# Input projection of a two-layer decoder trunk in three column sweeps, with seven products for eight on pairs of row tiles

**Trace summary.** One profiled execution on the slowest core, in us unless ns is written; L12 is line 12 of the kernel. 1 busy time (PEld: TensorE's weight loads), 2 busy tenths in 40 slices (PEclk: granted clock), 3 DMA queues, 4 the chain that ended last, 5 costly groups with the idle time before them and its releaser, 6 DMA issues. The chain is left out here.

```text
span 1886.0 us, 28719 instructions
## 1 busy us (share of the span) xinstructions
PE 1780.4 (94%) x10972; PEld 964.5 (51%) x10972; DVE 732.2 (39%) x1993; ACT 537.8 (29%) x1330; POOL 344.0 (18%) x368
## 2 busy tenths in 40 slices
PE   9999998999999999999999999989998998999992
PEld 5555555766645533333455555566775554333331
DVE  0212115666667622221321221266667565221224
ACT  2221216666612211111121121266664222111110
POOL 0433422030100011111122332310201001111110
PEclk9999999999999999999999999999999999999996
DMA  7001001102171499999761110102032526999998
GB/s 310 24 23 45 11 23 40 56 26 87 64 285 62 174 401 424 424 423 413 282 233 45 45 56 1 56 13 63 19 119 96 226 84 260 415 424 424 420 396 321
DMA packets 83543, 344.74 MB, mean 183 GB/s; under 512 B 14737, under 2 KB 26961, under 8 KB 57297
## 3 DMA queue, kind: packets, MB, share of 16 engines
q1 hardware_dynamic: 67568, 294.11, 39.6%
q0 software_dynamic: 11520, 33.57, 4.5%
q10 hardware_dynamic: 4320, 15.23, 2.2%
HBM read 313.34 MB, written 37.91 MB: 186 GB/s over the span
## 5 line engine op out<-in xcount | busy, mean ns | idle before, releaser
L428 PE MATMUL banks<-r_win,r_tile 128*128 128x384 f32 (+3 forms) x1536 | 523.4, 500 | 1.1 <-DMA r_win<-in_w_in_chunks 1.1
L428 PEld LDWEIGHTS banks<-r_win,r_tile 128*128 128x128 f32 x1536 | 289.9, 190 | 217.4 <-issue 54.1
L1969 PE MATMUL banks<-r_win,r_proj 128*32 128x512 f32 (+1 forms) x1104 | 200.7, 599 | 8.3 <-DMA r_proj<-in_w 3.7
L1150 ACT ACTIVATE r_win<-r_win 128x256 f32<-128x256 f32 (+7 forms) x256 | 177.2, 695 | 27.9 <-DVE r_win L1230 19.4
L1969 PE MATMUL banks<-r_proj 128*32 128x512 f32 (+1 forms) x608 | 157.1, 597 | 0.0
L1044 PE MATMUL banks<-r_win 64*128 64x512 f32 (+3 forms) x704 | 133.9, 499 | 21.1 <-DVE r_win L1210 11.9
L1055 PE MATMUL banks<-fixed,r_win 128*128 128x128 f32 x984 | 132.5, 280 | 2.4 <-ACT r_win L1158 2.4
L2465 DVE SCALAR_TENSOR_TENSOR r_proj<-banks,rs,r_proj 128x256 f32<-128x256 f32 x40 | 19.3, 483 | 290.3 <-ACT r_proj L2090 290.3
L1055 PEld LDWEIGHTS banks<-fixed,r_win 128*128 128x128 f32 x984 | 106.1, 141 | 45.6 <-issue 35.1
L504 ACT ACTIVATE r_proj<-banks,rx 128x384 f32<-128x384 f32 (+1 forms) x80 | 48.0, 601 | 278.1 <-PE banks L428 278.1
L1072 PE MATMUL banks<-r_win,r_proj 128*64 128x128 f32 x1968 | 126.6, 277 | 0.0
(11 more groups left out here) (256 smaller groups left out, 2428.2 us busy)
## 6 DMA issues: line engine op xcount, KB each, us to landing
r_win<-in_w SPq DMA_DIRECT2D x87, 1024.0 KB, 19.1
r_proj<-in_w SPq DMA_DIRECT2D x54, 1024.0 KB, 23.8
r_tile<-in_w SPq DMA_DIRECT2D x35, 1024.0 KB, 19.6
extra<-in_w SPq DMA_DIRECT2D x16, 1024.0 KB, 17.9
r_win<-in_w_in_chunks SPq DMA_DIRECT2D x6, 1536.0 KB, 15.3
r_proj<-in_w_o SPq DMA_DIRECT2D x2, 4096.0 KB, 13.8
residual<-r_tile ACTq DMA_DIRECT2D x16, 512.0 KB, 5.9
r_tile<-residual SPq DMA_DIRECT2D x16, 512.0 KB, 7.2
```

What stands on the lines that cost most here:

```text
L428: mm = pe.matmul(bk[b][:, 0:CHUNKS[c]], uT[j][:, k, :], w_ch[c][:, k, :], start=(k == 0), stop=(k == KT - 1))
L1150: nc.scalar.activation(p, p, ACT.Exp, bias=top, scale=-1.0, accum_out=den[:, x, it.j, it.qb:it.qb + 1]).then_inc(g.ex.sem, 1)
L1969: mm = pe.matmul(bk[2 + j][at, 0:2 * F].rearrange("p (c n) -> p c n", c=2), xT[j][:, k, at], w13[c][:, :, k, :], start=(k == 0), stop=(k = ...
```

**Old kernel.**

| | value |
|---|---|
| median of 3 runs | 1889.12 us (1887.34 to 1890.3) |
| span of the profiled execution | 1886.0 us |
| TensorE matmul busy | 1780.4 us, 94% |
| VectorE busy | 732.2 us, 39% |
| ScalarE busy | 537.8 us, 29% |
| GpSimd busy | 344.0 us, 18% |
| projection's matmuls (L428), both layers | 523.4 us in 1536 instructions |

**Computes.**

```python
D_MODEL, SEQ, DEPTH = 1024, 1024, 2
IN_SPLITS = (192, 128, 32, 768, 768, 4, 256, 256)   # sum 2404

def hybrid_layer(x, norm1_g, w_in, ...):
    u = rmsnorm(x, norm1_g)
    proj = u @ w_in
    cq, ckv, kr, pb, pc, fg, pdq, pdkv = jnp.split(proj, offs, axis=-1)
    qa = (rmsnorm(cq, mla_gcq) @ mla_wuq)      # mixer A, from the latents
    kva = (rmsnorm(ckv, mla_gckv) @ mla_wukv)
    ...                                        # RMS norm and rope per head
    oa = causal_block_attention(qa, ka, va)
    ob = dilated_attention(...pb...)           # mixer B
    oc = causal_block_attention(...pc..., cum) # mixer C, cum from fg
    od, _ = banded_attention(...pdq, pdkv...)  # mixer D
    h = x + concatenate([oa, ob, oc, od]) @ w_o
    return h + hierarchical_moe(rmsnorm(h, norm2_g), ...)
```

**Modification.** The 2404 columns become three sweeps of 768, 868 and 768 columns (mixer B; mixer D with the latents and the forget gates; mixer C), and each sweep goes over all eight tiles, so the turned rows of all tiles stay on chip. A unit is one sweep of one pair of tiles. The first unit is computed plainly, tile by tile, in two halves of the columns. Each of the other eleven takes the pair and the two column halves as a 2 x 2 block product over two halves of the inner dimension, with seven products of four blocks instead of eight. The sums of rows and of weights that this needs are made by VectorE (the weights' of the first sweep by GpSimd), and VectorE adds the seven products into four places in SBUF, from which ScalarE copies the scaled results. In layer 1 the rows of all tiles are added, turned and scaled during the first sweep. Latents are expanded and mixer A's heads treated during the third sweep. The weights come in four quarters a sweep.

```diff
-CHUNKS = (352, 384, 384, 384, 388, 512)
+SWEEPS = (384, 434, 384)
...
+        if layer > 0:
             for t in range(NT):
                 j = t % 2
...
+                sp.wait_ge(g.xa.sem, g.xa.at(layer - 1, 2 * (t + 1)))
+                sp.dma_start(s.out_f[t * P:(t + 1) * P], x_t[t]).then_inc(g.xs[j].sem, 16)
+                if t + 2 < NT:
+                    sp.wait_ge(g.x_sq.sem, g.x_sq.at(layer, t + 1))
                     load_y(sp, s, g, t + 2)
+                    if t >= 2:
+                        sp.wait_ge(g.xT.sem, g.xT.at(layer - 1, t + 1))
+                        sp.wait_ge(g.xs[j].sem, g.xs[j].at(layer - 1, 16 * (t // 2 + 1)))
+                    sp.dma_start(x_t[t + 2], s.h_dram[(t + 2) * P:(t + 3) * P]).then_inc(g.x[j].sem, 16)
+                if t in (1, 3):
+                    load_w_in(sp, s, g, layer, 1, (B11, B21) if t == 1 else (B12, B22))
...
+        def first_unit():
+            plain(0, 0, 0, half, 0)
+            plain(0, 0, half, KT, 0)
+            plain(0, 1, 0, half, 2)
             if layer > 0:
...
+                transpose_x(1)
+            plain(0, 1, half, KT, 2)
+            plain(1, 0, 0, half, 1)
+            plain(1, 0, half, KT, 1)
+            if layer > 0:
+                transpose_x(2)
+            plain(1, 1, 0, half, 5)
+            plain(1, 1, half, KT, 5)
+            if layer > 0:
+                transpose_x(3)
+
+        def product(unit, n):
+            sweep, p = divmod(unit, PAIRS_)
+            cols = SWEEPS[sweep]
+            t1, t2, n4 = sums(sweep)
+            a, b = 2 * p, 2 * p + 1
+
+            def whole(m):
+                return m.rearrange("p (k n) -> p k n", k=half)
+
+            rows, weights = (
+                (uT[a][:, 0:half], w_quarter(s, sweep, B11)), (whole(s2), whole(t2)),
+                (uT[a][:, half:KT], w_quarter(s, sweep, B21)), (whole(s3), w_quarter(s, sweep, B12)),
+                (whole(s1), whole(t1)), (uT[b][:, half:KT], whole(n4)), (whole(s4), w_quarter(s, sweep, B22)))[n]
+            bank = (PRODUCTS * (unit - 1) + n) % 3
+            if unit == 1 and n < 3:
+                pe.wait_ge(g.oa.sem, g.oa.at(layer, (1, 3, 2)[n]))
+            elif n == 3:
+                pe.wait_ge(g.fc.sem, g.fc.at(layer, unit))
             else:
...
+                read_by = SUMS_OUT * (unit - 1) + (-2, -1, 0, 0, 1, 2, 3)[n]
+                pe.wait_ge(g.us.sem, g.us.at(layer, read_by))
+            if n == 0:
+                if p == 0:
+                    pe.wait_ge(g.w_later.sem, g.w_later.at(layer, 64 * sweep))
+                if sweep == 0:
+                    pe.wait_ge(g.uT.sem, g.uT.at(layer, 2 * (2 * p + 2)))
+            if n in (1, 3, 6):
+                pe.wait_ge(g.ss.sem, g.ss.at(layer, 4 * (unit - 1) + {1: 2, 3: 3, 6: 4}[n]))
+            if n in (1, 3):
+                pe.wait_ge(g.ts.sem, g.ts.at(layer, 4 * sweep + {1: 2, 3: 4}[n]))
+            for k in range(half):
+                mm = pe.matmul(bk[bank][:, 0:cols], rows[:, k, :], weights[:, k, :], start=(k == 0),
+                               stop=(k == half - 1))
+            mm.then_inc(g.pp.sem, 1)
...
+        first_unit()
+        for unit in range(1, UNITS):
+            sweep, p = divmod(unit, PAIRS_)
+            nexts = (2 * p + 2, 2 * p + 3) if sweep == 0 and layer > 0 and p + 1 < PAIRS_ else ()
+            product(unit, 0)
+            if sweep == 2:
+                transpose_latents(2 * p)
+            product(unit, 1)
+            if sweep == 2:
+                transpose_latents(2 * p + 1)
+            product(unit, 2)
+            if nexts:
+                transpose_x(nexts[0])
+            if sweep == 2:
+                expand_latents(2 * p)
+            product(unit, 3)
+            product(unit, 4)
+            if nexts:
+                transpose_x(nexts[1])
+            if sweep == 2:
+                expand_latents(2 * p + 1)
+            product(unit, 5)
+            product(unit, 6)
+
+    @block.scalar
+    def _(act):
...
+            c11, c12, c21, c22 = aside(sweep)
+            nexts = (2 * p + 2, 2 * p + 3) if sweep == 0 and p + 1 < PAIRS_ else ()
+            act.wait_ge(g.pp.sem, g.pp.at(layer, products_to(unit, 1)))
+            act.wait_ge(g.oa.sem, g.oa.at(layer, 4 * (unit - 1) + 1))
+            nc.scalar.activation(c11, bk[PRODUCTS * (unit - 1) % 3][:, 0:cols], ACT.Copy).then_inc(g.fc.sem, 1)
+            if sweep == 2:
+                latents_out(2 * p)
+                latents_out(2 * p + 1)
+            if unit > 2 * PAIRS_:
+                head_roots(group_of[0, p - 1])
+            act.wait_ge(g.us.sem, g.us.at(layer, SUMS_OUT * (unit - 1) + 2))
+            if sweep == 0:
+                act.wait_ge(g.x_r.sem, g.x_r.at(layer, 2 * p + 2))
+            quarter_out(sweep, 0, 2 * p, c11)
+            if nexts:
+                square_x(nexts[0])
+            if unit <= 2 * PAIRS_:
+                head_roots(unit - 1)
+            act.wait_ge(g.us.sem, g.us.at(layer, SUMS_OUT * (unit - 1) + 5))
+            quarter_out(sweep, 1, 2 * p + 1, c22)
+            if unit > 2 * PAIRS_:
+                head_roots(group_of[2, p - 1])
+            act.wait_ge(g.us.sem, g.us.at(layer, SUMS_OUT * (unit - 1) + 6))
+            quarter_out(sweep, 0, 2 * p + 1, c21)
+            if nexts:
+                square_x(nexts[1])
+            act.wait_ge(g.us.sem, g.us.at(layer, SUMS_OUT * (unit - 1) + 7))
+            quarter_out(sweep, 1, 2 * p, c12)
+            if sweep == 1:
...
+        def weight_sum(sweep, n):
+
+            t1, t2, n4 = sums(sweep)
+            to, a, b = ((t1, flat_quarter(sweep, B12), flat_quarter(sweep, B11)),
+                        (t2, flat_quarter(sweep, B22), t1), (n4, flat_quarter(sweep, B21), t2))[n]
+            if n == 0:
+                dve.wait_ge(g.w_later.sem, g.w_later.at(layer, 64 * sweep))
+                if sweep == 2:
+                    dve.wait_ge(g.pp.sem, g.pp.at(layer, products_to(PAIRS_ - 1, 7)))
+            else:
+                dve.wait_ge(g.ts.sem, g.ts.at(layer, 4 * sweep + n))
+            v.tensor_tensor(to, a, b, ALU.subtract).then_inc(g.ts.sem, 1)
...
+        def row_sum(unit, n):
+
+            p = unit % PAIRS_
+            a, b = u_turned(s, 2 * p), u_turned(s, 2 * p + 1)
+            h = half * P
+            to, x, y, op = ((s1, b[:, 0:h], b[:, h:2 * h], ALU.add), (s2, s1, a[:, 0:h], ALU.subtract),
+                            (s3, a[:, 0:h], b[:, 0:h], ALU.subtract), (s4, a[:, h:2 * h], s2, ALU.subtract))[n]
+            if n == 0 and unit < PAIRS_:
+                dve.wait_ge(g.uT.sem, g.uT.at(layer, 2 * (2 * p + 2)))
+            if unit > 1:
+                dve.wait_ge(g.pp.sem, g.pp.at(layer, products_to(unit - 1, (5, 2, 4, 7)[n])))
+            if n in (1, 3):
+                dve.wait_ge(g.ss.sem, g.ss.at(layer, 4 * (unit - 1) + (1, 2)[n // 2]))
...
+            def product_sum(n):
+                to, a, product, earlier = ((c12, c11, 1, 0), (c11, c11, 2, 0), (c21, c12, 3, 1), (c12, c12, 4, 3),
+                                           (c22, c21, 4, 3), (c21, c21, 5, 5), (c12, c12, 6, 4))[n]
+                bank = bk[(PRODUCTS * (unit - 1) + product) % 3]
+                dve.wait_ge(g.pp.sem, g.pp.at(layer, products_to(unit, product + 1)))
+                if n == 0:
+                    dve.wait_ge(g.fc.sem, g.fc.at(layer, unit))
+                    dve.wait_ge(g.oa.sem, g.oa.at(layer, 4 * unit))
+                if earlier:
+                    dve.wait_ge(g.us.sem, g.us.at(layer, SUMS_OUT * (unit - 1) + earlier))
+                v.tensor_tensor(to, a, bank[:, 0:cols], ALU.add).then_inc(g.us.sem, 1)
+
+            if nexts and layer > 0:
+                add_rows(nexts[0])
+            product_sum(0)
+            if nexts and layer > 0:
+                add_rows(nexts[1])
+            product_sum(1)
+            if sweep == 2:
+                expanded_out(2 * p)
+            if unit <= 2 * PAIRS_:
+                sum_squares(unit - 1)
+            product_sum(2)
+            if nexts:
+                evac_x(nexts[0])
+            if unit > 2 * PAIRS_:
+                sum_squares(group_of[2, p - 1])
+            product_sum(3)
+            product_sum(4)
+            head_scales(unit - 1 if unit <= 2 * PAIRS_ else group_of[0, p - 1])
+            if nexts:
+                evac_x(nexts[1])
+            if sweep == 2:
+                expanded_out(2 * p + 1)
+            if unit + 1 < UNITS:
+                row_sum(unit + 1, 0)
+                row_sum(unit + 1, 1)
+            product_sum(5)
+            if unit + 1 < UNITS:
+                row_sum(unit + 1, 2)
+            product_sum(6)
+            if unit + 1 < UNITS:
+                row_sum(unit + 1, 3)
+            if unit > 2 * PAIRS_:
+                head_scales(group_of[2, p - 1])
+            if sweep == 2:
+                sum_squares(group_of[0, p])
+            for t in nexts:
+                root_x(t)
+            if PAIRS_ < unit <= 2 * PAIRS_:
```

(168 more changed lines are left out.)

642 lines of the change are left out of this document (317 added, 325 removed).

**Outcome.** Change in run time: -2.3%.

The changed kernel took 1844.74 us (median of 4 runs, 1841.56 to 1848.09); the kernel before took 1888.5 us beside it. The ratio is 0.9766, with a 95% interval of 0.975 to 0.9782: 43.8 us faster. The forecast was 1835 us.

The account below looks back on a forecast made before the run. The prediction took TensorE to bound the projection: 64 us of matmuls removed, less some 10 us of waits, of which a shorter start returns 1 or 2, a net gain of about 54 us. It forecast 1835 us, range 1822 to 1856.

Parts of the forecast that it names:

- That TensorE bounds the projection and removed products shorten it: Projection, both layers: four forms fill 263.5 of roughly 275 us in layer 0, so removing matmuls shortens the span.
- Nearly one for one: Projection, both layers: each microsecond of matmuls taken away on TensorE shortens the span by almost as much.
- The size of the removed work, 64 us: Projection matmuls: one product in eight gone from eleven of twelve units, 231.5 us for 263.5, 32 us a layer.
- About 10 us of waits in the projection: TensorE waiting in the projection: 3 to 6 us in layer 0, 5 to 8 us in layer 1.
- the ring of three banks: PSUM banks in the projection: freed only when VectorE has added the product; three cover two products or about 5 us.
- much stands in one VectorE queue: Projection: weight sums, layer 1's added rows and waits on GpSimd's squares share the queue of the product sums; no separate size.
- rows that came late for a sweep of some 75 us: Layer 1's first sweep: all rows must arrive within some 75 us where there were 270; part of 5 to 8 us.
- the forecast's other side: Projection: nearly every unit waits about 3 us for VectorE, ScalarE and GpSimd; 22 units, 66 us, about 1892 us; slower 0.03.
- 12 to 14 us a unit: VectorE's estimated work per projection unit, with reductions and evacuations, against 18 to 21 us of matmuls; hidden on average.
- The shorter start, 1 or 2 us: Start of the kernel: a shorter start gives back 1 or 2 us of some 10 us of waits.
- That nothing behind the projection changes: Stages after the projection: the forecast's sum had no term for them, neither gain nor loss.
- the 54 forecast: Whole kernel: net gain of about 54 us, from 64 us removed less waits, with the shorter start.

**Why the prediction was right in its direction and 10 us too low.**

**That TensorE bounds the projection and removed products shorten it: right.** This is the main cause of the 43.8 us. The changed three-sweep kernel with all products put back to eight took 1884.59 us, the changed one 1844.74 us: 39.9 us come from seven products for eight. The other 4 us come from the new order, since that eight-product kernel stands at 0.9983 (0.9972 to 0.9994) of the kernel before. "Nearly one for one" was too much: 39.9 us came of 59.5 us of removed work.

**The size of the removed work, 64 us: too large, it is 59.5 us.** The prediction divided the busy time of a group by its count and took the kernel before by its four groups' sum, 263.5 us. Groups on TensorE overlap by the drain of their last matmul (a block lasts 3.08 us and the next starts after 2.92), so sums of busy time contain tails twice. From start to start the 384-column instruction costs 0.3225 us and the 434-column one 0.3646 us, and by that measure the removed work is 29.7 us a layer. This is 4.5 of the 10 us.

**About 10 us of waits in the projection (3 to 6 us in layer 0, 5 to 8 in layer 1): right in size, the reasons right in part.** Measured inside the two stages were 4.7 us in layer 0 and 6.1 us in layer 1, where the kernel before had none and 1.1 us; with eight products the same sweeps had none in layer 0 and 2.2 us in layer 1. Against that kernel the two stages lost 11.4 of the 59.5 us. The waits do not come from the ring of three banks in the second and third sweep: with 0.55 to 0.61 us a sum VectorE waited for TensorE before nearly all of them, and from 90 to 260.5 us TensorE was busy without a gap. They come from the first sweep, and there the prediction's point that much stands in one VectorE queue holds.

- In layer 0, 3.1 us: four row sums queued behind two reciprocals that waited for ScalarE. With the row sums put first the kernel took 1839.59 us, 5.1 us less; this wait and 0.6 us less idle time in layer 1 explain 3.7 of them.
- In layer 0, 1.6 us, which the prediction did not have: VectorE's two scalings of turned rows took 2.20 and 3.91 us beside GpSimd's long weight sums, and 0.69 us each in the two kernels without these sums. The wait of TensorE for them is 0.9 to 2.1 us in the five kernels with these sums and is missing in the other two.
- In layer 1, rows that came late for a sweep of some 75 us, as the prediction said, and in the longest wait (2.9 us) product sums and reductions ahead of a scaling as well. Issuing the second sweep's weights later changed nothing that could be measured (1843.89 us). 1.5 us of these waits are there with eight products too.

With eight products in the first sweep alone the kernel took 1847.71 us: 15.5 us of products put back cost 3.0 us, so seven products are worth 3 us of 15.5 there. With eight products in the third sweep alone it took 1859.84 us, so they are worth 15.1 of 20.6 us there. What is left for the second is 39.9 - 3.0 - 15.1 = 21.8 of 23.3 us; that is a difference, not a run, and each of these numbers can be off by some 3 us.

**That nearly every unit waits about 3 us and the time is 1892 us, the forecast's other side: it did not happen.** The work of VectorE was put at 12 to 14 us a unit; measured in layer 0 it was 12.2, 9.4 and 13.2 us a unit in the three sweeps, against 19 to 23 us that a unit lasted in the last two.

**The shorter start, 1 or 2 us: right.** The first matmul of the projection began at 8.4 us, not 10.2.

**That nothing behind the projection changes, which the sum took for granted: true of attention only because two effects cancel.** Attention took 230.9 and 231.0 us before and 230.7 and 232.4 us in the changed kernel. With eight products in the same sweeps it took 228.1 us in each layer: the new order had opened 5.7 us, and the seven products gave back 6.9. With only the last unit of each layer's projection put back to eight, it took 226.4 and 228.4 us. At the end of the last seven-product unit VectorE still has a product sum and reductions queued ahead of attention's first copies; TensorE waits 1.38 us more there and then runs at a granted clock of 0.50 (1.2 GHz) for about 10 us in layer 0 and 14 us in layer 1, against about 3.4 us with eight products, and none in layer 0 with only the last unit plain. The Trainium skill, "TensorE: Matmul & The Clock Gate", Terms, puts the penalty of time at the lower clock at that time times one minus the ratio. By it, as an estimate, the 10 us less at the lower clock that each layer had with the last unit plain are worth 5 us; the stages were 4.3 and 4.0 us shorter.

**Where the 10 us went.** In the profiled runs the two projections and the start gained 24.1 + 22.1 + 1.8 = 48.0 us, 6 us less than the 54 forecast: 4.5 us from the size of the removed work, the rest from waits and from 3.4 us at the lower clock in layer 1. The measured gain is 43.8 us, 4.2 us less again, so behind the projection the changed kernel is slower than the one before. Attention has 1.2 us of that, and the stages of output, routing and experts the rest. In the profiled run these took 861.0 us against 854.0, but that run was 3.4 us slower than the median.

**What stays open.** In the two profiled runs the eight-product kernel took 35.7 us more than the changed one. With the 11.4 us in the projection, the 6.9 us in attention and 5.4 us in the later stages (861.0 against 855.6 us) that is 59.4 of the 59.5 us removed. The loss in the later stages is not shown to be fixed: the five other kernels with seven products somewhere stand at 855.6 to 860.0 us. Part of it is the clock. Layer 1's output and routing had a mean granted clock of 0.97 in the changed kernel and took 147.8 us, 1.00 and 144.0 us in the kernel before; with eight products it was layer 0's that had 0.97 and took 148.0 us. That the late rows of layer 1 wait for the store and reload of their own places was argued from the timeline and not tried alone, nor was the end of the last unit with only VectorE's order changed.

**What to carry to other kernels.**

Price removed matmuls from start to start in the timeline, not from the busy time of their group. Ask of every stretch whether the operands are there when the shorter work asks for them: the same saving brought 3 of 15.5 us in the sweep where rows still arrive, and, as a difference of runs, 21.8 of 23.3 us in the second, where all is on chip. Look at the seam behind the changed stage too: work that keeps a helper engine busy up to the last product is paid by the first steps of the next stage. Keep short operations that wait for another engine behind the ones that TensorE needs next. And when long element-wise work is moved to GpSimd, look at what VectorE does at that moment.

**What the hardware showed that was not expected.**

**A short wait and a long stretch at the lower clock.** At the start of attention all kernels in three sweeps have the same three waits of TensorE, 0.87, 1.41 and 2.4 us; the four with seven products in the last unit have 1.38 us more ahead of them. In attention's first 30 us their granted clock stood at 0.50 for 10.2 to 13.7 us in layer 0 and 3.4 to 13.7 us in layer 1, that of the other three for 0 to 3.4 and 3.4 to 6.8 us. So the wait makes the long stretch likely, not certain. In layer 0 of the changed kernel TensorE was busy 2.34 us from 262 to 268 us, and the granted clock then stood at 0.50 from 268 to 278 us. The Trainium skill, "TensorE: Matmul & The Clock Gate", Part 1 (the HAM clock gate), says that the throttled state is the default and activity releases it; the trace agrees, in that this fall follows a stretch in which TensorE mostly stood idle.

**GpSimd and VectorE slowed each other down.** GpSimd's squares of 128x512 took 1040 ns each in layer 0 of the kernel before, 1039 ns with eight products in three sweeps, and 1485 ns in the changed kernel.

```profile
L974 POOL TENSOR_TENSOR extra<-r_proj 128x512 f32<-128x512 f32 x22 | 32.2, 1485 | 55.0 <-ACT r_proj L657 41.2 <-DVE r_proj L840 11.9 <-DVE ssq L813 1.9
```

In the other direction, a VectorE scaling with both inputs in SBUF took 3.91 us instead of 0.69: it started at 19.44 us, and ended 0.55 us after GpSimd's weight sum of 19.11 to 22.80 us. In layer 1 the same scaling reads the turned rows from PSUM, and beside the same weight sum, at 918.23 us, it kept its 0.69 us. The Trainium skill, "SBUF — State Buffer", section "SBUF: two separate sides", says that a VectorE operation with two SBUF inputs and a GpSimd operation that reads SBUF hold a shared port pair in turn, the later one waiting. The row sums and layer 0's scalings are such operations, and the rows agree with it. For the squares no run shows that their slowing cost time at the end; the slowed scalings held TensorE up for 1.6 us.
